# Key pages and modulation slabs on four column groups of TensorE, with an earlier return of key slots

## The diff under test

Modulation: the four column blocks of a slab now go to four groups of 32 columns of TensorE, into one PSUM bank; they are turned by four full transposes instead of sixteen small ones. Only 12 of the 24 slabs stand ahead of the projections, the other 12 in twos behind the chunks of the first three projections, whose order changes. Keys: a chunk's slot is counted as used when its turning is over, not after its scores; the scores go chunk by chunk, with the four head pairs on four column groups. The rows of the score matrix are then ordered by pair before sample, and the copies of the weights put them back. Cut to its core:

```diff
-        for c in range(3):
-            for k in range(DT):
-                stream.append(("w", w_ada[:, k, c * SLOTW:(c + 1) * SLOTW]))
...
-        PROJ = [Q_MB, K_MB, Q_SB, K_SB, V_SB, V_MB]
+        PROJ = [Q_MB, K_MB, V_SB, V_MB, Q_SB, K_SB]
+        slabs = [(c, k) for c in range(3) for k in range(DT)]
+        AHEAD, BETWEEN = DT + DT // 2, 2
+        for c, k in slabs[:AHEAD]:
+            add_modulation(c, k)
...
+        for at, c in enumerate(PROJ):
+            for kh in range(2):
+                add_half(w_in, BW * c, kh)
...
+                n = AHEAD + BETWEEN * (2 * at + kh)
+                beside[at, kh] = slabs[n:n + BETWEEN]
+                for cc, k in beside[at, kh]:
+                    add_modulation(cc, k)
...
             def copy_weights(gi):
...
-                act.activation(c3(AT[:, 0:PAGES, :].rearrange("p a b -> p (a b)"), 512), PS[:, 5:7, :], ACT.Copy)
...
+                for b in range(4):
+                    act.activation(AT[:, 0:PAGES, :].rearrange("x g (b p r) -> x g b p r", b=4, p=PAIRS)[:, :, b],
+                                   PS[:, 5:7, :].rearrange("x c (g p b r) -> x (c g) b p r", p=PAIRS, b=4, r=2 * NNEW)[:, :, b],
+                                   ACT.Copy)
...
-                        last = mm(PS[0:9, 4 - 4 * (c % 2) + q, :], sT[:, k, :], slot4(n)[:, q, :], k == 0, k == DT - 1)
...
+                for q in range(4):
+                    last = mm(PS[32 * q:32 * q + 9, 3, :], sT[:, k, :], slot4(n)[:, q, :], k == 0, k == DT - 1)
+                last.then_inc(used, 1)
...
-                for m in range(16):
-                    last = T.transpose(PS[:, bank, 9 * m:9 * m + 9], mod_rows[0:9, c % 2, m * P:(m + 1) * P], ident[0:9, 0:9])
+                if c:
+                    pe.wait_ge(mod_ready, c)
+                for m in range(4):
+                    last = T.transpose(PS[:, 7, m * P:(m + 1) * P], mod_rows[:, c % 2, m * P:(m + 1) * P], ident)
...
+                    if q % 2:
+                        for c, k in between[q // 2]:
+                            modulation(c, k)
...
-                if at == 1:
+                if at == 4:
                     pe.wait_ge(mod_ready, 3)
...
+                        if hh in (1, 2) and pg == 0 and p == 0:
+                            last.then_inc(used, 1)
...
-            def pair_scores(gi, hh):
+            def row_scores(gi, hh):
                 g = gi % 2
+                hf, b = divmod(hh, 4)
                 for s in (kt_act, kt_dve):
-                    pe.wait_ge(s, 2 * (8 * gi + hh + 2))
+                    pe.wait_ge(s, 2 * (8 * gi + hh + 1))
                 for p in range(PAIRS):
-                    for q in (hh, hh + 1):
-                        hf, b = divmod(q, 4)
-                        last = mm(PS[32 * b:32 * b + 32, 2 + hf, :], QP[:, 4 * g + b, p, :], KT(q)[:, p, :], p == 0, p == PAIRS - 1)
-                        if p == PAIRS - 1:
-                            last.then_inc(used, 1)
+                    last = mm(PS[32 * p:32 * p + 32, 2 + hf, :], QP[:, 4 * g + b, p, :], KT(hh)[:, p, :], b == 0, b == 3)
+                    if hh < 6 and p == 0:
+                        last.then_inc(used, 1)
...
-                for hh in range(0, 8, 2):
+                for hh in range(8):
                     if hh < 6:
                         turn_keys(gi, hh + 2)
-                        turn_keys(gi, hh + 3)
-                    pair_scores(gi, hh)
+                    row_scores(gi, hh)
```

More of the change, by code:

```diff
@@ L111, in constants @@
     put("sin", np.sin(ang).transpose(1, 0, 2).reshape(P, -1))
-    b, t = i // (HEADS * NNEW), i % NNEW
+    b, t = i % (HEADS * NNEW) // (2 * NNEW), i % NNEW
     kb, kt = np.arange(NSM) // NNEW, np.arange(NSM) % NNEW
@@ L190, in build @@
         vn = [c3(carve(NT * BW), BW) for _ in range(2)]
+        oT_at = cursor[0]
         oT = [c3(carve(PAIRS * NTOK), NTOK) for _ in range(2)]
@@ L203, in build @@
         W_end = cursor[0]
-        mod_rows = c3(carve(2 * SLOTW, vn_at), SLOTW)
+        mod_rows = c3(carve(2 * 512, oT_at), 512)
         cursor[0] = W_end
@@ L356, in build, with add_modulation, add_half @@
         w_br = [t["w_br_sb"][0].rearrange("(k p) n -> p k n", p=P), t["w_br_mb"][0].rearrange("(k p) n -> p k n", p=P)]
-        stream = []
-        for c in range(3):
-            for k in range(DT):
-                stream.append(("w", w_ada[:, k, c * SLOTW:(c + 1) * SLOTW]))
+        stream, mod_chunk = [], {}
+        def add_modulation(c, k):
+            mod_chunk[c, k] = len(stream)
+            stream.append(("w", w_ada[:, k, c * SLOTW:(c + 1) * SLOTW]))
+        def add_half(w, col, kh):
+            stream.append(("w4", w[:, 4 * kh:4 * kh + 4, col:col + 512]))
         def add_cols(w, col):
             for kh in range(w.shape[1] // 4):
-                stream.append(("w4", w[:, 4 * kh:4 * kh + 4, col:col + 512]))
+                add_half(w, col, kh)
         Q_SB, K_SB, V_SB, Q_MB, K_MB, V_MB = range(6)
-        PROJ = [Q_MB, K_MB, Q_SB, K_SB, V_SB, V_MB]
-        for c in PROJ:
-            add_cols(w_in, BW * c)
+        PROJ = [Q_MB, K_MB, V_SB, V_MB, Q_SB, K_SB]
[3 more added lines that the diff above has]
+            add_modulation(c, k)
+        beside = {}
+        PROJ_END = []
+        for at, c in enumerate(PROJ):
+            for kh in range(2):
+                add_half(w_in, BW * c, kh)
+                if kh:
+                    PROJ_END.append(len(stream))
+                n = AHEAD + BETWEEN * (2 * at + kh)
+                beside[at, kh] = slabs[n:n + BETWEEN]
+                for cc, k in beside[at, kh]:
+                    add_modulation(cc, k)
+        MOD_END = [mod_chunk[c, DT - 1] + 1 for c in range(3)]
         page_chunk, GATE_END, BRANCH_END = {}, [], []
@@ L436, in await_chunk @@
                 eng.wait_ge(paged[n % SLOTS], lands[n][1])
-        MOD_END = [DT * (c + 1) for c in range(3)]
-        PROJ_END = [MOD_END[-1] + 2 * (c + 1) for c in range(6)]
         OUT_END = [BRANCH_END[-1] + 2 * (c + 1) for c in range(2)]
@@ L587, in pad_queries @@
             def pad_queries(r):
-                for p in range(PAIRS):
-                    for s in range(2):
-                        rows = slice(HD * s, HD * s + HD)
+                for s in range(2):
+                    rows = slice(HD * s, HD * s + HD)
+                    for b in range(4):
+                        at = 2 * NNEW * b + NNEW * s
                         ins = pool.tensor_copy(
-                            QP[rows, :, p, (2 * p + s) * NNEW:(2 * p + s + 1) * NNEW],
-                            qT[r][rows, p, NPR:NTOK].rearrange("p (b t) -> p b t", t=NNEW))
+                            QP[rows].rearrange("x (g b) a c -> x b g a c", b=4)[:, b, :, :, at:at + NNEW],
+                            qT[r][rows, :, NPR:NTOK].rearrange("x a (g b t) -> x b g a t", b=4, t=NNEW)[:, b])
                 ins.then_inc(qp_ready, 1)
@@ L724, in mix_highs, with copy_modulation @@
                     act.activation(mix_part(h)[0], raw_half(h), ACT.Copy).then_inc(mix_high, 1)
[L727 to L731, removed]
+            def copy_modulation(c):
                 act.wait_ge(used, MOD_END[c])
@@ L734, in _ @@
                     act.wait_ge(mod_fill, 1)
-                bank = 4 - 4 * (c % 2)
-                act.activation(c3(mod_rows[0:9, c % 2, :], 512), PS[0:9, bank:bank + 4, :], ACT.Copy).then_inc(mod_copy, 1)
+                act.activation(mod_rows[:, c % 2, :], PS[:, 3, :], ACT.Copy).then_inc(mod_copy, 1)
+            copy_modulation(0)
+            mix_highs(0, 2)
+            act.wait_ge(h_ready, 1)
+            act.activation(hP[0], hT[:, :, :], ACT.Copy).then_inc(hp_high, 1)
             def head_rstd(r):
@@ L755, in _ @@
                 last.then_inc(proj_free, 1)
+                if at in (0, 2):
+                    copy_modulation(1 + at // 2)
                 if at == 1:
@@ L835, in copy_weights @@
                     act.wait_ge(pt_fill, gi)
-                act.activation(c3(AT[:, 0:PAGES, :].rearrange("p a b -> p (a b)"), 512), PS[:, 5:7, :], ACT.Copy)
-                act.activation(AT[0:NSM, PAGES, :], PS[0:NSM, 7, 0:P], ACT.Copy).then_inc(aw_copy, 1)
+                for b in range(4):
+                    act.activation(AT[:, 0:PAGES, :].rearrange("x g (b p r) -> x g b p r", b=4, p=PAIRS)[:, :, b],
+                                   PS[:, 5:7, :].rearrange("x c (g p b r) -> x (c g) b p r", p=PAIRS, b=4, r=2 * NNEW)[:, :, b],
+                                   ACT.Copy)
+                act.activation(AT[0:NSM, PAGES, :].rearrange("x (b p r) -> x b p r", b=4, p=PAIRS),
+                               PS[0:NSM, 7, 0:P].rearrange("x (p b r) -> x b p r", p=PAIRS, b=4), ACT.Copy).then_inc(aw_copy, 1)
             def copy_product(gi):
@@ L1047, in _, with modulation @@
                 V.tensor_copy(xT[:, 4 * q:4 * q + 4, a:a + m], c3(PS[:, n + 2, :], P)[:, :, 0:m]).then_inc(set_copy, 1)
-            def modulation(c, bank):
+            def modulation(c):
```

(61 more changed lines are left out.)

## The computation

```python
sh1, sc1, ga1, sh2, sc2, ga2 = jnp.split(silu(c) @ w_ada + b_ada, 6)     # "modulation": 9 rows x 6144
h = rms_norm(x, g_norm1) * (1 + sc1) + sh1
q_sb, k_sb, v_sb, q_mb, k_mb, v_mb, g_sb, g_mb = split(h @ w_in)         # projections, 512 columns each
q_mb, k_mb = rope(rms_norm(q_mb)), rope(rms_norm(k_mb))
z = einsum(q, k_past) * scale          # scores against 8 pages of 128 keys for each of 8 samples
a = weights(z)                         # stick-breaking, or softmax over chosen blocks
o = a @ v_past + a_new @ v_new
x = x + ga1 * merge(o_sb, o_mb, g_sb, g_mb)
x = x + ga2 * experts(rms_norm(x, g_norm2) * (1 + sc2) + sh2)
```

## Where the time went without the edit

| | before |
|---|---|
| median of 3 runs | 1843.49 us (1843.08 to 1843.88) |
| profiled execution, its own time | 1841.95 us |
| its span in the profile | 1840.3 us |
| TensorE matmul busy | 1594.0 us (87%) |
| VectorE, ScalarE, GpSimd busy | 426.9, 303.5, 305.4 us |
| mean granted TensorE clock | 0.925 of full |
| DMA | 546.90 MB, mean 297 GB/s |

### One profiled run, no edit

One profiled execution on the slowest core, in us unless ns is written; L12 is line 12 of the kernel. 1 busy time (PEld: TensorE's weight loads), 2 busy tenths in 40 slices (PEclk: granted clock), 3 DMA queues, 4 the chain that ended last, 5 costly groups with the idle time before them and its releaser, 6 DMA issues.

```text
span 1840.3 us, 18997 instructions
## 1 busy us (share of the span) xinstructions
PE 1594.0 (87%) x6899; PEld 775.9 (42%) x6899; DVE 426.9 (23%) x771; ACT 303.5 (16%) x486; POOL 305.4 (17%) x289
## 2 busy tenths in 40 slices
PE   7997966766788974999999999998989999989973
PEld 2257644343437974443433433433424324324321
DVE  1227322324331226211111111211111112111016
ACT  1123322323233421001001000100100100101001
POOL 0045421312112741000001001000000000000003
PEclk9999977888989986999999999989999989999996
DMA  8854353737467444789999999999999999999983
GB/s 273 276 180 138 118 184 118 264 124 251 166 212 262 157 162 172 262 298 368 392 381 392 396 391 390 395 386 393 391 389 394 391 389 393 387 392 390 391 345 134
DMA packets 225825, 546.90 MB, mean 297 GB/s; under 512 B 15503, under 2 KB 15583, under 8 KB 222338
## 3 DMA queue, kind: packets, MB, share of 16 engines
q1 hardware_dynamic: 207392, 496.93, 73.7%
q0 software_dynamic: 17440, 45.73, 6.9%
q10 hardware_dynamic: 898, 3.01, 0.4%
HBM read 542.19 MB, written 15.47 MB: 303 GB/s over the span
## 4 chain that ended last, share of the span: by engine, by line
PE 67%; SPq 10%; DVE 9%; DMA 9%; issue 3%; ACT 2%; POOL 0%; ACTq 0%; POOLq 0%; DVEq 0%
PE PS L1480 60%; SPq L503 8%; DMA wide<-in_w_gu 5%; PE PS L1640 4%; SPq L506 1%; DMA ring<-in_cache_mb_k 1%; PE PS L1803 1%; DVE arena L1422 1%; DMA ring<-in_cache_sb_k 1%; DVE arena L1421 1%; DVE arena L1117 1%; DMA arena<-in_x_sample 1%; DVE arena L1116 0%; DMA ring<-in_w_in 0%; PE PS L1616 0%
## 5 line engine op out<-in xcount | busy, mean ns | idle before, releaser
L1480 PE MATMUL PS<-wide,arena 128*64 128x512 f32 (+1 forms) x3072 | 899.2, 618 | 35.9 <-DMA wide<-in_w_gu 33.9
L1480 PEld LDWEIGHTS PS<-wide,arena 128*64 128x64 f32 (+1 forms) x3072 | 327.6, 157 | 572.5 <-issue 568.4
L647 POOL DMA_INDIRECT choice_rows<-arena,rows_of x32 | 32.6, 1020 | 779.5 <-ACT arena L978 348.9
L580 POOL TENSOR_TENSOR WL<-ring,WL 128x1024 fp32r<-128x1024 f32 x48 | 117.4, 2457 | 179.6 <-ACT WL L724 179.5
L1640 PE MATMUL PS<-cst,ring 128*128 128x128 f32 x512 | 83.1, 338 | 60.5 <-issue 43.1
L1480 PE MATMUL PS<-WH,WL 128*128 128x288 f32 x768 | 107.9, 302 | 7.9 <-DVEq L1265 5.4
L1480 PEld LDWEIGHTS PS<-WH,WL 128*128 128x128 f32 x768 | 106.5, 194 | 11.7 <-DVEq L1265 5.7
L1640 PEld LDWEIGHTS PS<-cst,ring 128*128 128x128 f32 x512 | 78.6, 180 | 71.2 <-issue 60.4
L1480 PE MATMUL PS<-ring,small 128*9 128x512 f32 x192 | 82.9, 592 | 0.8 <-DVEq L1055 0.5
L1480 PE MATMUL PS<-WL,WH 128*128 128x512 f32 (+1 forms) x288 | 71.2, 410 | 10.2 <-POOL WL L580 10.2
L724 ACT ACTIVATE WL<-ring 128x1024 fp32r<-128x1024 f32 x56 | 58.6, 1056 | 123.8 <-PE PS L1480 79.2
(11 more groups left out here) (268 smaller groups left out, 1172.6 us busy)
## 6 DMA issues: line engine op xcount, KB each, us to landing
wide<-in_w_gu SPq DMA_DIRECT2D x256, 1024.0 KB, 14.9
wide<-in_w_down SPq DMA_DIRECT2D x128, 1024.0 KB, 15.3
ring<-in_w_ada SPq DMA_DIRECT2D x24, 1024.0 KB, 4.9
ring<-in_w_in SPq DMA_DIRECT2D x20, 1024.0 KB, 5.1
ring<-in_cache_sb_k SPq DMA_DIRECT2D x32, 256.0 KB, 3.5
ring<-in_cache_sb_k POOLq DMA_DIRECT2D x32, 256.0 KB, 4.3
ring<-in_cache_sb_v SPq DMA_DIRECT2D x32, 256.0 KB, 3.6
ring<-in_cache_sb_v POOLq DMA_DIRECT2D x32, 256.0 KB, 4.5
```

Of the source, the lines that this page charges most:

```text
L580: pool.tensor_tensor(low, raw_half(h), high.bitcast(F32), ALU.subtract).then_inc(mix_low, 1)
L647: pool.indirect_dma_start(Y4.rearrange("t (h n) -> (t h) n", h=n), bass.IndirectOffsetOnAxis(ap=rows_of[:, at, 0:1], axis=0), yb[:, 0:D // ...
L1480: return T.matmul(out, lhsT, rhs, start=start, stop=stop, skip_group_check=True)
```

## Timing with the edit

Run time went down by 6.6%.

The changed kernel takes 1720.75 us (median, 1720.09 to 1725.26) against 1843.46 us: a ratio of 0.934, 95% interval 0.932 to 0.936, 122.7 us less. The forecast was 1740 us, 1695 to 1785.

What follows compares the result with a forecast made beforehand. TensorE was taken to set the pace of both changed stretches, front and scores: 1843.5 - 43 (front) - 64 (scores) + 4 (finer weight copies) = 1740 us, 8 in 10 between 1695 and 1785.

Steps and rivals of the forecast that it cites:

- Front, forecast 43 us: Before the keys: projections start 56 us earlier, slabs between chunks give 13 us back, net gain 43 us.
- The start of the projections at 55 us: Front: projections start near 55 us, 56 us earlier, after eight slabs and some 20 us of copy, turn, norm and split.
- the eighth slab: Front: loading sets the pace at 2.8 us a slab; eight slabs from about 9 us end near 34 us.
- The twelve slabs between the chunks: Projections: twelve slabs at 0.9 us each on TensorE, plus a few load waits, give 13 us back.
- a few waits for loads: Projections: waits added to 12 x 0.9 us of slabs, making 13 us given back together.
- its case for ending slower: Column groups don't overlap, loads starve projections, rotary work delays them, clock drops cancel scores' gain: about 1855 us; slower 0.04.
- Key stage, forecast 64 us: Keys: slots free during turning, loads run on, scores halve; four groups gain 64 us in all.
- the count of 15 to 17 us for each group: Keys: gain for each of four groups, as the first four of eight chunks are there already.
- The forecast's own prices for the other four chunks: Keys: a pair of chunks takes about 16.1 us before; a chunk about 3 us instead of 8 after.
- Four column groups: Modulation and scores: four groups share the array, an estimated 0.9 us a slab; key scores halve.
- Copies of the weights, forecast 4 us back: Scores: the finer copies of the weights give back about 4 us.

## Afterwards

### Why the prediction was right, and where its sizes were off

The main cause: in the key stage (from the first key transpose to the last score) TensorE stood waiting for slots of the ring. A slot came free only after the scores of a pair of chunks, so the load of the next pair began when TensorE had nothing left to turn. The idle time ahead of the key transposes went from 60.5 to 17.6 us, and the transposes themselves from 83.1 to 67.3 us at a higher clock. With the early return of the slots alone, scores as before, the kernel took 1739.1 us and its key stage 208.8 us, against 273.4 before and 193.1 in the changed kernel; with four column groups alone (pairs of chunks, slots free after the scores) the kernel took 1768.1 us and its key stage 244.8 us. The second cause is the front (all that lies ahead of the first key transpose), 35.4 us, which four column groups for the modulation slabs give for the most part: with all slabs left ahead of the projections (1728.9 us) 28 us of it remain.

Point by point:

- **Front, forecast 43 us, measured 35.4 us in the profile (38 to 42 us by the kernel with the key stage alone changed, which took 1760.6 us).** The start of the projections at 55 us was nearly right: 58.05 here, 54.9 to 57.5 in three other kernels with the same front. The part ahead of it was not quite as forecast, for the eighth slab ended at 38.8 us and not near 34 (the forecast's own figures, 9 us and eight loads of 2.8 us, make 31.4). The twelve slabs between the chunks cost nearly what was forecast, 12 x 0.95 = 11.4 us instead of 10.8. Short was the term for a few waits for loads, some 2 us. Three waits for split weights cost 2.1, 2.5 and 1.7 us, because the next chunk of weights is loaded only behind the slabs (with all slabs ahead, the first four projections ran through without a wait):

```profile
69.94 8.88 DMA ring<-in_w_in
79.98 2.35 POOL WL L597
82.38 10.48 PE PS L1504 x52
92.87 9.73 DMA ring<-in_w_in
103.76 2.35 POOL WL L597
```

  These are the longer lines of the chain of waits after the change (start, us, what): 8.9 and 9.7 us from the return of a slot to the landing of the chunk of weights in it. And 8.56 us went to a wait that the forecast named only in its case for ending slower, and not in its sum: the fifth projection may not write its PSUM bank until VectorE has added the third modulation part, which the change puts behind the rotary work. With that addition moved ahead of the last rotary tile, the wait was 2.67 us and the kernel took 1709.1 us. The projections took 124.9 us (58.05 to 182.93) instead of 107.1, so 17.8 us were given back where 13 had been counted, although 10.2 us of waits that the kernel before had in its projections (9.32 and 0.92 us, both for split weights) are gone.

- **The wait of 8.56 us stands behind VectorE's rotary work, and that takes longer than its work alone.** The timeline after the change, GpSimd's split and VectorE's rotary work side by side:

```profile
134.36 2.40 POOL L597 TENSOR_TENSOR WL<-ring,WL 128x1024 fp32r<-128x1024 f32 x1 [0.44 <-ACT WL L742]
134.43 2.88 DVE L1130 TENSOR_TENSOR arena<-arena,small 128x512 f32<-128x512 f32 x1 [2.44 <-ACT small L759]
137.34 0.69 DVE L1131 TENSOR_TENSOR arena<-arena,small 128x512 f32<-128x512 f32 x1
...
142.54 0.69 DVE L1130 TENSOR_TENSOR arena<-arena,small 128x512 f32<-128x512 f32 x1
```

  The same multiplication takes 0.69 us when no split is under way at its start, and 2.88 us when it starts within a split of GpSimd; it ends 0.55 us after the split does. The Trainium skill, "SBUF — State Buffer", section "Who interferes with whom", says that a VectorE instruction with two inputs in SBUF contends with a GpSimd instruction that reads SBUF. The same page of the Trainium skill, section "SBUF: two separate sides", has the one that starts first keep the shared ports for its whole instruction while the other waits. The trace agrees: 2.88 us against 0.69. Four operations of this loop were held up in this way between 134 and 151 us, 8.6 us in all, as much as TensorE waited; no run takes the splits away, so it is not shown that the wait would go with them.

- **Key stage, forecast 64 us, measured 80.3 us.** The mechanism was right: loads run on while chunks are turned, and a chunk takes 2.9 us (forecast 3). Mis-sized was the count of 15 to 17 us for each group, made because the first four of its eight chunks are there already: the groups gained 18.5 to 21.4 us. The forecast's own prices for the other four chunks, two pairs of 16.1 us before and four chunks of 3 us after, make 20 us a group and 81 in all, and it gave no reason for counting less. In the first group the four chunks already there gained 1.9 us (11.8 to 9.9 us, up to the scores of the second chunk) and the rest 17.8 us (32.6 to 14.8). By kind, over all groups, 42.9 us came from idle time, 24.4 us from the scores (58.0 to 33.6) and 15.8 us from faster transposes, 83.1 us for the 80.3 that the stage became shorter. The last term is the clock, which the forecast didn't name, though its 3 us a chunk needs it: 32 transposes behind a wait took 6.5 us at a granted clock of 0.56; now 16 take 1.97 us at full clock, so 32 take 3.9 us.

- **Four column groups.** The forecast took half the time of two groups, 0.9 us for a chunk; it is 1.06 us with its start, and 1.92 us for two chunks in a row. The Trainium skill, "TensorE: Matmul & The Clock Gate", section "Measured speedup vs the span model", gives 2.38 times for three column tiles; here four give 3.46 / 0.95 = 3.6 times for a slab, and no run here has three.

- **Copies of the weights, forecast 4 us back, measured 0.7 us.** Five copies of ScalarE stand where two stood, but they keep it busy for 5.8 us in all where it was 5.1. The idle time of TensorE behind them went from 5.4 to 6.1 us for all four groups, in the costliest groups of the page before and after:

```profile
L1480 PE MATMUL PS<-arena 128*32 128x32 f32 (+5 forms) x392 | 55.4, 404 | 9.1 <-ACT arena L837 5.4
```

```profile
L1504 PE MATMUL PS<-arena 128*32 128x32 f32 (+5 forms) x392 | 41.0, 409 | 9.7 <-ACT arena L860 6.1
```

The 19 us by which the time lies below the forecast are then: behind the first key transpose 86.0 us were gained (121.4 us of the spans less 35.4) where 60 were forecast (64 less 4), and the front gave 8 us less. The two misses have opposite signs, so the total came nearer to the forecast than its largest part: in that there was luck. The strongest case for a slower kernel, column groups that don't overlap, failed at this first condition: they do, by the 3.6 times above.

### What to carry to other kernels

In a ring of slots, count a slot as used at the last instruction that reads it, not at the end of the work that it feeds: here that alone shortened the key stage from 273.4 to 208.8 us, about 65 of 80 us, and it needs neither memory nor a faster engine. When a stage is freed of its waits, add what the clock gives back to the work that remains; a sum of removed waits alone comes out too small. Before work is moved between other work, look for the one late result that its consumer then waits for: 6 of the 8.6 us of such a wait were had by moving one addition of VectorE ahead of its last rotary tile.

### What was not expected of the hardware

Two means against the same waits overlap, early return and steps of one chunk. On four column groups, taking away the early return cost 26.5 us, and going back to pairs of chunks another 25.7 us (52.2 - 26.5); with early return, pairs and two column groups together cost only 18.1 us. Operations of VectorE that take 0.4 to 0.7 us alone took 2.1 to 2.9 us beside a split of GpSimd, in both kernels. And a slab of modulation took 1.05 us at full clock, but up to 1.90 us behind waits for its load, at a granted clock of 0.50, when all slabs stood ahead of the projections. That lost little, since TensorE waited 18.2 us in all for loads of slabs there.
